# Stores of the first product issued by ScalarE on its own DMA queue, behind its copies, in place of SyncE

## The chip, the cores and the metric

The kernel runs on one core of a Trainium2 chip. The metric is the device time of one execution in microseconds; for the kernel before it is the median of 3 runs. TensorE (PE) does the matrix products, VectorE (DVE), ScalarE (ACT) and GpSimd (POOL) the elementwise work, and SyncE (SP) issues most DMAs. Each engine works through its own list of instructions in order and meets the others only at semaphores. DMAs are issued on three queues here: SP's (q1 in the profile), ACT's (q10) and POOL's (q0); all three are served by the same 16 DMA engines.

## The reference, cut to what matters

The layer has an attention and convolution part and then an expert-retrieval feed-forward part ("PEER"), for 1024 tokens of width 1024. Only the second matters for the change:

```python
q = (xb @ w_q).reshape(T, PEER_HEADS, 2, PEER_QDIM // 2)
s = einsum('thpc,hpkc->thpk', q, sub_keys)
top_s, top_i = top_k(s, 16)                    # per head and half
best_s, best_c = top_k(sums of pairs, 16)      # ids = i1 * 128 + i2, one of 16384 experts
g = softmax(best_s)
act = gelu(einsum('td,thkd->thk', xb, u_tab[ids]), approximate=False)
out = einsum('thk,thkd->td', g * act, v_tab[ids])
```

Each token picks 128 rows (8 heads, 16 each) of two tables U and V of 16384 x 1024 float32 (64 MB each).

## The kernel before, in words

The first half of the tokens (four tiles of 128) and the second half are treated differently. For tile 0 the chosen rows of U are gathered and multiplied on DVE (`gather_dot` on POOL, `dot` on DVE, L1257). For tiles 1 to 3 PE computes the product with all of U, which is called the first product or `hidden` here, and it is written to DRAM; later POOL gathers single elements of it. For the second half PE computes products with all of U and all of V in the last stage (`group`), and the chosen weights come in as a dense tensor `gates`, built by one-hot products in the stage of the first product.

The stage of the first product runs from about 750 to 1457 us. It goes over 32 blocks B of 512 experts, and each block over 4 quarters of the contraction, so Q runs from 0 to 127. For one quarter:

- SP loads 512 KB of U into one of 4 slots of `xraw` (`load_x(Q)`, L386), once DVE has read the slot for quarter Q - 4 (`lx_ready`).
- ACT copies it to a rounded half `hx` (`high_u`, L750); it waits for that load and for PE to have used the buffer four quarters ago. DVE subtracts for the remainder `lx` (`low_wide`, L1087).
- PE does 3 x 2 x 3 = 18 matmuls (`hidden_quarter`, L1592) into three PSUM banks, one for each token tile. Banks go around in 4 slots over the blocks.
- Behind the last quarter of a block ACT copies the three banks to slots of `hst`, 4 slots of 128 x 512 float32 (`evict`, L767). Before it writes a slot it waits for that slot's last store to land (`hst_out`). With 3 tiles a block and 4 slots, the first copy of a block needs a store of the block before the last, and the second and third copies need the first and second store of the last block.
- `store_hidden(B)` on SP (L391 to L399) then waits for each copy (`h1_free`) and issues one 256 KB store for each slot to `hidden` in DRAM. For the last block the copies go to `hlast` and the stores count on `hlast_out` (L397).

The order of SP's list is: for each B, `load_x` of quarters 4B+7 to 4B+10, then `store_hidden(B)`. At B = 0 it also stores `x_rows` (2 x 2 MB) ahead of the stores. At B = 29 it waits, behind the stores, for all stores of `gates` and then loads `xh` and `xl` back (L439, L440, 2 MB each), ahead of the load of the last quarter, Q = 127. At B = 31 it loads two slots of `u_raw`, waits for all `hst` stores, loads the first `gt` (which lies over `hst`), stores `hlast`, and goes on to the loads of the last stage (`load_group`, L451 to L463).

From Q = 21 to Q = 115 there is a second thread of work in the same quarters, the one-hot products of `gates`: every three quarters there are two hot blocks n (`hot_quarter(n)` = 21 + 3n/2). DVE writes `marks` (L1199), ACT a plain copy (`plain`, L798), POOL a scaled copy (L514), PE multiplies them behind its quarter (`hot_block`, L1578, 8 matmuls for each of two PSUM banks), and ACT reads the two banks (`gather`, L787). PE's next hot block waits until ACT has read the banks. Every fourth hot block (Q = 25, 31, 37, ... 115) ACT issues a 2 MB store of `gates` on its own queue (L791), whose pieces are 512 bytes long. From Q = 41 on POOL gathers 128 times 128 rows of U (512 KB each, L542) into 3 slots, and DVE multiplies them (L1257) between its `lx`.

ACT's list for quarter Q is: if it ends a block, the three `evict`; `split_quarter(Q + 4)`, which is `high_u(Q + 4)` and at times an exponential; at times `selected`; `gather(n)` and `plain(n + 2)` for hot blocks; at times a gelu.

Of the kernel before, what the change touches and what calls it, by code (L numbers as in the profile page):

```python
# [5 lines left out]
P = 128  # L6
# [37 lines left out]
PT = HT - 1  # L44
HSLOTS = 4
# [7 lines left out]
NB = NKEY // 4  # L53
WIDTH = 4 * P
KQ = 2
QB = DK // KQ
# [65 lines left out]
def quarter_of_step(k):  # L122
    return next(Q for Q in range(QUARTERS) if picks_done(Q) > k)


def stores(slot):
    return len(range(slot, (NB - 1) * PT, HSLOTS))
# [6 lines left out]
def hot_quarter(n):  # L134
    return 21 + n * 3 // 2
# [6 lines left out]
def quarter_of_dot(k):  # L142
    return next(Q for Q in range(QUARTERS) if dots_done(Q) > k)
# [10 lines left out]
def decoder_block(nc, x, xT, w_in, w_out, w_q, keysT, uT, uX, u_tab, v_tab, ffn_g, consts, params, final_g, out):  # L154

    gates = nc.dram_tensor("gates", (NG, P, HALF // SUB, GC, SUB), F32, kind="Internal").ap()
    hidden = nc.dram_tensor("hidden", (PT * P, PITCH), F32, kind="Internal").ap()
# [12 lines left out]
    def at(offset, name, shape, dt=F32):  # L170

        with ExitStack() as there:
            if offset:
                there.enter_context(nc.sbuf_tensor(f"below_{name}", [P, offset // 4], F32))
            return there.enter_context(nc.sbuf_tensor(name, shape, dt))

    def sem(name):
        return ctx.enter_context(nc.semaphore(name))

    with ctx:  # L180
# [48 lines left out]
        hst = at(HN + 16384, "hst", [P, HSLOTS, WIDTH])  # L229
# [31 lines left out]
        hlast = at(0, "hlast", [P, PT, WIDTH])  # L261
# [40 lines left out]
        def sems(names):  # L302
            return [sem(n) for n in names.split()]
# [16 lines left out]
        hx_ready, lx_ready, x_used, h1_ready, h1_free = sems("hx_ready lx_ready x_used h1_ready h1_free")  # L320
        hst_out = [sem(f"hst_out{n}") for n in range(HSLOTS)]
# [3 lines left out]
        xt_in, xt_ready, dot_read, dot_done, hlast_out = sems("xt_in xt_ready dot_read dot_done hlast_out")  # L325
# [30 lines left out]
        def _(sp):  # L356
# [18 lines left out]
            def load_wq(m):  # L375
                if m >= 2:
                    sp.wait_ge(wql_ready, m - 1)
                sp.dma_start(wqbuf[:, m % 2, :, :], w_q[m]).then_inc(wq_in_slot[m % 2], 16)

            def load_x(Q):  # L380
                if Q >= QB:
                    sp.wait_ge(lx_ready, Q - QB + 1)
                else:
                    sp.wait_ge(xl_ready, 2 * DK)
                b, r = divmod(Q, QB)
                sp.dma_start(xraw[:, r, :, :], uX[b, :, r * KQ:(r + 1) * KQ, :]).then_inc(xraw_in[r], 16)  # L386

            def load_gates(g):
                sp.dma_start(gt[:, :, :, :], gates[g]).then_inc(g_in, 16)

            def store_hidden(B):  # L391
                for n in range(PT):
                    e = B * PT + n
                    sp.wait_ge(h1_free, e + 1)
                    dst = hidden[n * P:(n + 1) * P, B * WIDTH:(B + 1) * WIDTH]
                    if B == NB - 1:
                        sp.dma_start(dst, hlast[:, n, :]).then_inc(hlast_out, 16)  # L397
                    else:
                        sp.dma_start(dst, hst[:, e % HSLOTS, :]).then_inc(hst_out[e % HSLOTS], 16)  # L399

            load_wq(0)
            load_wq(1)
            sp.wait_ge(wo_ready, NT)
# [10 lines left out]
            for B in range(NB):  # L414
                for Q in range(QB * (B + 1) + 3, min(QB * (B + 2) + 3, QUARTERS)):
                    load_x(Q)
                if B == 0:
                    sp.dma_start(x_rows[0], xh[1][:, :, :].bitcast(F32)).then_inc(x_out, 16)
                    sp.dma_start(x_rows[1], xl[1][:, :, :].bitcast(F32)).then_inc(x_out, 16)
                if B == X_BLOCK:  # L420

                    sp.wait_ge(rows_out, 16)
                    sp.wait_ge(sel_ready, FIRST_PICKS)
                    sp.dma_start(uring[1][:, :], h_rows[:, 0, :]).then_inc(xt_in, 16)
                    sp.dma_start(uring[2][:, :], ffn_g.partition_broadcast(P)).then_inc(xt_in, 16)
                if B == NB - 1:
                    for c in range(2):
                        sp.wait_ge(lx_ready, QUARTERS - QB + c + 1)
                        sp.dma_start(u_raw[:, c, :], uT[c]).then_inc(u_in[c], 16)

                    for slot in range(HSLOTS):
                        sp.wait_ge(hst_out[slot], 16 * stores(slot))
                    load_gates(0)
                store_hidden(B)
                if B == hot_quarter(HT * BLOCKS - 1) // QB + 1:
                    for b in range(2):
                        sp.wait_ge(gates_out[b], 16 * (HALF // SUB // 2))
                    sp.wait_ge(hot_scaled, HT * BLOCKS + RAW)
                    sp.dma_start(xh[1][:, :, :].bitcast(F32), x_rows[0]).then_inc(x_back, 16)  # L439
                    sp.dma_start(xl[1][:, :, :].bitcast(F32), x_rows[1]).then_inc(x_back, 16)  # L440
                    sp.wait_ge(gp_ready, HT * BLOCKS * HQ + ROWS_CREDIT)
# [150 lines left out]
        def _(act):  # L592
# [148 lines left out]
            def high_u(Q):  # L741
                B, r = divmod(Q, QB)
                act.wait_ge(xraw_in[r], 16 * (B + 1))
                if Q == 2:
                    act.wait_ge(ks_ready, 2 * HP)
                elif B and r == QB - 1:
                    act.wait_ge(h1_ready, B * PT)
                elif B:
                    act.wait_ge(x_used, (B - 1) * (QB - 1) + r + 1)
                nc.scalar.copy(hx[r][:, :, :], xraw[:, r, :, :]).then_inc(hx_ready, 1)  # L750
# [10 lines left out]
            def evict(B, n):  # L761
                e = B * PT + n
                act.wait_ge(h1_ready, e + 1)
                if B < NB - 1 and e >= HSLOTS:
                    act.wait_ge(hst_out[e % HSLOTS], 16 * (e // HSLOTS))
                dst = hlast[:, n, :] if B == NB - 1 else hst[:, e % HSLOTS, :]
                nc.scalar.copy(dst, ps[:, e % HSLOTS, :]).then_inc(h1_free, 1)  # L767

            def exps(i):
                act.wait_ge(best_ready, i + 1)  # L770
                nc.scalar.activation(best[:, :, :], best[:, :, :], ACT.Exp).then_inc(exp_ready, 1)

            def selected(i):
                act.wait_ge(selT_ps, i + 1)
                if i < HT:
                    nc.scalar.copy(selI[:, i, :, :, :], ps[:, 6, 0:2 * P].rearrange("p (d b t) -> p b d t", d=2, b=BLOCKS))
                    nc.scalar.copy(selG[:, i, :], ps[:, 6, 2 * P:3 * P]).then_inc(selT_ready, 1)
# [23 lines left out]
            def split_quarter(Q):  # L801
                if Q < QUARTERS:
                    high_u(Q)
                for p in range(NT):
                    if quarter_of_step(p * STEPS_PICK + 6) == Q - 3:
                        exps(p)
# [15 lines left out]
            def split_u(g, c):  # L822
                act.wait_ge(u_in[c % 2], 16 * (g * (GC // 2) + c // 2 + 1))
                nc.scalar.copy(uh[:, c % 2, :, :].rearrange("p k e -> p (k e)"), u_raw[:, c % 2, :]).then_inc(uh_ready, 1)

            for Q in range(QUARTERS):
                if Q == QUARTERS - 1:
                    for c in range(2):
                        act.wait_ge(x_used, (NB - 1) * (QB - 1) + c + 1)
                        split_u(0, c)  # L830
                if Q % QB == QB - 1:
                    for n in range(PT):
                        evict(Q // QB, n)
                split_quarter(Q + QB)
                for i in range(HT):
                    if quarter_of_step((TURNED[i] + 1) * STEPS_PICK - 1) + 1 == Q:
                        selected(i)
                if Q == hot_quarter(0) - 2:
                    act.wait_ge(rows_out, 16)
                    for n in range(ROWS):  # L840
                        plain(*divmod(n, BLOCKS))
                for n in range(HT * BLOCKS):
                    if hot_quarter(n) == Q:
                        gather(n)
                        if n + ROWS < HT * BLOCKS:
                            plain(*divmod(n + ROWS, BLOCKS))
                for c in range(DOT_CHUNKS):
                    if quarter_of_dot((c + 1) * PER_GROUP - 1) + 1 == Q:
                        gelu_values(c)
# [879 lines left out]
```

## Time and profile before

| | us |
|---|---|
| median of 3 runs (2947.22 to 2948.15) | 2948.07 |
| the profiled execution | 2946.86 |
| its span | 2945.0 |
| PE busy | 2793.1 (95%) |
| DVE busy | 2343.9 (80%) |
| ACT busy | 976.2 (33%) |
| POOL busy | 1602.0 (54%) |
| bytes moved by DMA | 685.16 MB, 233 GB/s on average |

The busy shares are averages over stages with different limits. In a view of waits, "A <- B: total, times, longest" says that A's engine sat idle before that instruction until B released it. Landing is the time from a DMA's issue to its last byte's semaphore.

### The profile page before, as it was taken

The page shows a single profiled execution, that of the slowest core. Times are in us where ns is not written, and L with a number is a line of the kernel's source. Part 1 is how long each engine was busy: PE and PEld are TensorE (multiplying, and loading weights), DVE is VectorE, ACT ScalarE, POOL GpSimd, SP SyncE. Part 2 cuts the span into 40 slices and gives each one's busy share as a digit, 9 for nine tenths or more (in the row PEclk, how much of TensorE's full clock was granted, in tenths as well). Part 3 has the DMA queues.
Part 4 walks back from the last instruction along what each step waited for, and adds up shares of the span by engine and source line. Part 5 has one row for each costly group of instructions (what it writes and reads, how often), then busy time and mean ns, then how long its engine had stood idle before and what let it go on. Part 6 is the DMA issues. An engine that isn't in the chain of part 4 may idle for free.

```text
span 2945.0 us, 33748 instructions
## 1 busy us (share of the span) xinstructions
PE 2793.1 (95%) x12016; PEld 2145.6 (73%) x12016; DVE 2343.9 (80%) x3821; ACT 976.2 (33%) x1335; POOL 1602.0 (54%) x1235
## 2 busy tenths in 40 slices
PE   7999689999799999999889999999999999999998
PEld 3546544688588888788667777777777777777776
DVE  2786943577999788888578988888889888888886
ACT  2014242311245656666222232322323223222233
POOL 1999500011012556665357777777777777777640
PEclk9999589999899999999989999999999999999999
DMA  3110010212346999999988888889889888888883
GB/s 122 36 50 30 29 43 0 79 42 81 128 163 194 316 324 344 329 349 325 368 329 298 313 297 305 317 296 313 302 300 319 294 307 310 301 315 291 314 293 139
DMA packets 253976, 685.16 MB, mean 233 GB/s; under 512 B 31984, under 2 KB 97648, under 8 KB 248432
## 3 DMA queue, kind: packets, MB, share of 16 engines
q0 software_dynamic: 104448, 335.81, 33.2%
q1 hardware_dynamic: 83568, 313.65, 29.6%
q10 hardware_dynamic: 65792, 33.56, 4.0%
q8 instruction: 95, 1.56, 0.2%
q14 instruction: 73, 0.60, 0.1%
HBM read 611.60 MB, written 71.30 MB: 232 GB/s over the span
## 4 chain that ended last, share of the span: by engine, by line
PE 57%; DVE 25%; DMA 7%; issue 4%; DVEq 3%; POOL 2%; ACT 2%; SPq 0%; ACTq 0%; POOLq 0%
PE ps L1627 21%; PE ps L1619 14%; PE ps L1550 6%; DVE ps L1240 6%; DMA vring<-in_u_tab,idsA 5%; PE ps L1592 4%; DVE hnT L921 4%; PE ps L1478 3%; PE ps L1387 2%; DVE ul L1213 2%; DVE lx L1087 2%; DVE vring L1257 2%; DMA u_raw<-in_uT 1%; DVE wl L1307 1%; PE ps L1347 1%
## 5 line engine op out<-in xcount | busy, mean ns | idle before, releaser
L554 POOL DMA_INDIRECT vring<-in_v_tab,idsA x512 | 553.6, 1081 | 322.1 <-DVE ps L1240 184.4
L1240 DVE SCALAR_TENSOR_TENSOR ps<-vring,hsel,ps 128x1024 f32<-128x1024 f32 x508 | 652.0, 1284 | 16.0 <-DMA vring<-in_v_tab,idsA 0.9
L529 POOL DMA_INDIRECT hsel<-hidden,idsE x384 | 437.4, 1139 | 126.2 <-issue 109.0
L1627 PE MATMUL ps<-vh,wh 128*128 128x512 f32 x1024 | 403.6, 394 | 25.4 <-DVE wl L1307 25.4
L1619 PE MATMUL ps<-xh,uh 128*128 128x512 f32 x1024 | 408.4, 399 | 11.6 <-DVE ul L1213 10.8
L1627 PE MATMUL ps<-vh,wl 128*128 128x512 f32 x1024 | 406.2, 397 | 0.0
L1619 PE MATMUL ps<-xh,ul 128*128 128x512 f32 x1024 | 405.0, 396 | 0.0
L1627 PE MATMUL ps<-vl,wh 128*128 128x512 f32 x1024 | 403.9, 394 | 0.0
L1619 PE MATMUL ps<-xl,uh 128*128 128x512 f32 x1024 | 402.7, 393 | 0.0
L1592 PE MATMUL ps<-hx,xh 128*128 128x512 f32 x768 | 312.5, 407 | 36.1 <-DVE lx L1087 31.9
L859 ACT CAST vh<-v_raw 128x1024 fp32r<-128x1024 f32 x128 | 134.0, 1047 | 604.7 <-PE ps L1627 599.5
L1592 PE MATMUL ps<-lx,xh 128*128 128x512 f32 x768 | 308.2, 401 | 0.0
L1592 PE MATMUL ps<-hx,xl 128*128 128x512 f32 x768 | 306.3, 399 | 0.0
L542 POOL DMA_INDIRECT vring<-in_u_tab,idsA x128 | 179.4, 1401 | 184.4 <-DVE vring L1257 161.6
L514 POOL TENSOR_TENSOR hot<-marks,selG 128x1024 f32<-128x1024 bf16 x64 | 132.1, 2064 | 217.7 <-DVE marks L1199 128.5
L1627 PEld LDWEIGHTS ps<-vh,wh 128*128 128x128 f32 x1024 | 192.9, 188 | 78.3 <-DVE wl L1307 34.3
L1619 PEld LDWEIGHTS ps<-xh,uh 128*128 128x128 f32 x1024 | 192.7, 188 | 72.2 <-DVE ul L1213 28.8
L1318 DVE TENSOR_TENSOR acc<-acc,ps 128x512 f32<-128x512 f32 x256 | 174.9, 684 | 77.5 <-PE ps L1627 77.0
L505 POOL TENSOR_TENSOR wql<-wqbuf,wqh 128x1024 fp32r<-128x1024 f32 x16 | 38.1, 2382 | 352.2 <-ACT wqh L711 352.2
L1627 PEld LDWEIGHTS ps<-vl,wh 128*128 128x128 f32 x1024 | 193.0, 188 | 46.4
L1619 PEld LDWEIGHTS ps<-xh,ul 128*128 128x128 f32 x1024 | 192.5, 188 | 45.5
L1619 PEld LDWEIGHTS ps<-xl,uh 128*128 128x128 f32 x1024 | 192.5, 188 | 44.8
(188 smaller groups left out, 4994.9 us busy)
## 6 DMA issues: line engine op xcount, KB each, us to landing
xraw<-in_uX SPq DMA_DIRECT2D x128, 512.0 KB, 6.6
u_raw<-in_uT SPq DMA_DIRECT2D x128, 512.0 KB, 7.1
v_raw<-in_v_tab SPq DMA_DIRECT2D x128, 512.0 KB, 5.6
gates<-gbuf ACTq DMA_DIRECT2D x16, 2048.0 KB, 23.1
gt<-gates SPq DMA_DIRECT2D x32, 1024.0 KB, 8.0
hidden<-hst SPq DMA_DIRECT2D x93, 256.0 KB, 8.6
wqbuf<-in_w_q SPq DMA_DIRECT2D x16, 512.0 KB, 3.5
vring<-in_v_tab,idsA POOLq DMA_INDIRECT x512, 5.7
```

The costliest lines, as they stand in the source:

```text
L514: nc.gpsimd.tensor_tensor(hot[:, b % ROWS, 1, :, :].rearrange("p (c e) k -> p c e k", e=2), marks[:, b % RAW, 1, :, :, :].rearrange("p c k ...
L529: nc.gpsimd.indirect_dma_start(out=hsel[:, n, k:k + 1], out_offset=None, in_=hidden_items, in_offset=bass.IndirectOffsetOnAxis(ap=idsE[:, ...
L542: nc.gpsimd.indirect_dma_start(out=uring[k % US][:, :], out_offset=None, in_=u_rows, in_offset=bass.IndirectOffsetOnAxis(ap=idsA[:, 0, k:k ...
L554: nc.gpsimd.indirect_dma_start(out=vring[q % VS][:, :], out_offset=None, in_=v_rows, in_offset=bass.IndirectOffsetOnAxis(ap=idsA[:, n, k:k ...
L859: nc.scalar.copy(vh[:, c, :], v_raw[:, c % VR, :]).then_inc(vh_ready, 1)
L921: nc.vector.scalar_tensor_tensor(out=y, in0=ubuf[:, c, bass.ds(k, T)], scalar=par[:, bass.ds(k + CW + c * TAPS, 1)], in1=y, op0=ALU.mult, ...
L1240: nc.vector.scalar_tensor_tensor(out=bank2(6), in0=vring[slot][:, :], scalar=w, in1=bank2(6), op0=ALU.mult, op1=ALU.add).then_inc(cb_done, 1)
L1318: nc.vector.tensor_tensor(dst, dst, ps[:, 2 + k % 4, :], ALU.add).then_inc(op_free, 1)
L1550: last = mm(ps[:, 2 * (m % 2) + half, :], w[:, m % 2, k, :], xx[:, k, :], start=k == 0 and xx is xh[half] and w is wqh, stop=k == DK - 1 a ...
L1592: last = mm(ps[:, e % HSLOTS, :], w[:, k, t0:t0 + P], u[quarter][:, kk, :], start=k == 0 and w is xh[0] and u is hx, stop=k == DK - 1 and ...
L1619: last = mm(ps[:, c % 2, :], w[:, c % 2, k, :], xx[:, k, :], start=k == 0 and w is uh and xx is xh[1], stop=k == DK - 1 and w is ul)
L1627: last = mm(ps[:, 2 + k % 4, :], w[:, c, tt * P:(tt + 1) * P], v[:, c, dh * 512:(dh + 1) * 512], start=c == 0 and w is wh and v is vh, sto ...
```

## The change

The function `store_hidden` moves from SP's list to ACT's, with `act.wait_ge` and `act.dma_start` in place of `sp.wait_ge` and `sp.dma_start`. It is called in ACT's loop over the quarters, at the last quarter of a block, behind the three `evict` and behind `split_quarter(Q + 4)`, ahead of `gather` and `plain`. Sizes, slots, semaphores and the waits of others on them stay. SP's list has no stores of the first product any more.

```diff
-            def store_hidden(B):
-                for n in range(PT):
-                    e = B * PT + n
-                    sp.wait_ge(h1_free, e + 1)
-                    dst = hidden[n * P:(n + 1) * P, B * WIDTH:(B + 1) * WIDTH]
-                    if B == NB - 1:
-                        sp.dma_start(dst, hlast[:, n, :]).then_inc(hlast_out, 16)
-                    else:
-                        sp.dma_start(dst, hst[:, e % HSLOTS, :]).then_inc(hst_out[e % HSLOTS], 16)
...
                         sp.wait_ge(hst_out[slot], 16 * stores(slot))
                     load_gates(0)
-                store_hidden(B)
                 if B == hot_quarter(HT * BLOCKS - 1) // QB + 1:
...
+            def store_hidden(B):
+                for n in range(PT):
+                    e = B * PT + n
+                    act.wait_ge(h1_free, e + 1)
+                    dst = hidden[n * P:(n + 1) * P, B * WIDTH:(B + 1) * WIDTH]
+                    if B == NB - 1:
+                        act.dma_start(dst, hlast[:, n, :]).then_inc(hlast_out, 16)
+                    else:
+                        act.dma_start(dst, hst[:, e % HSLOTS, :]).then_inc(hst_out[e % HSLOTS], 16)
...
                         evict(Q // QB, n)
                 split_quarter(Q + QB)
+                if Q % QB == QB - 1:
+                    store_hidden(Q // QB)
                 for i in range(HT):
```

## Rows read from the trace of the kernel before

**Rows 1.** Windows of core 0; the last three columns: granted clock, DMA share, GB/s.
```profile
945.00:1393.00 448.00, 439.25 (x2326) 372.39 (x2325) 382.24 (x627) 280.36 (x322) 265.23 (x169) 0.99 0.97 328
1393.00:1460.00 67.00, 59.50 (x241) 46.58 (x240) 36.09 (x51) 18.04 (x24) 21.30 (x16) 0.95 0.98 363
```
**Rows 2.** Waits of all engines, 945 to 1393 us: total, times, longest.
```profile
ACT hx L750 <- DMA xraw<-in_uX: 64.2, 29, 8.5
PE ps L1592 <- DVE lx L1087: 4.9, 5, 3.4
PE ps L1578 <- ACT gbuf L787: 2.9, 2, 1.7
ACT hst L767 <- DMA hidden<-hst: 0.9, 1, 0.9
```
**Rows 3.** Waits of PE, 750 to 945 us.
```profile
PE ps L1592 <- ACT hst L767: 3.2, 1, 3.2
```
**Rows 4.** Waits of PE, 1393 to 1460 us.
```profile
PE ps L1592 <- DVE lx L1087: 6.8, 4, 4.7
```
**Rows 5.** Waits of SP's queue over the whole span.
```profile
SPq L386 <- DVE lx L1087: 612.9, 121, 46.7
SPq L399 <- ACT hst L767: 3.9, 3, 1.5
```
**Rows 6.** DMA queues, 1040 to 1180 us: packets, MB, share of 16 engines.
```profile
q1 hardware_dynamic: 6190, 17.83, 37.5%
q10 hardware_dynamic: 17709, 9.03, 22.1%
```
**Rows 7.** Source L791, ACT's stores of gates: issue in ns, and landing.
```profile
L791 ACTq DMA_DIRECT2D gates<-gbuf x16: 366/366/383, 892.2 to 1394.5; - x16
DMA to landing us min/median/max: 10.7/23.1/31.8
```
**Rows 8.** Source L399, SP's stores of hst: landing.
```profile
DMA to landing us min/median/max: 4.3/8.6/19.7
```
**Rows 9.** Timeline of ACT, 1092 to 1132 us: start, us, instruction, idle before.
```profile
1093.89 0.37 ACTq L791 DMA_DIRECT2D gates<-gbuf  x1
...
1104.28 1.05 ACT L750 CAST hx<-xraw 128x1024 fp32r<-128x1024 f32 x1 [2.11 <-DMA xraw<-in_uX]
...
1124.83 1.56 ACT L767 COPY hst<-ps 128x512 f32<-128x512 f32 x3
...
1127.21 2.13 ACT L787 COPY gbuf<-ps 128x512 f32<-128x512 f32 x2
```
**Rows 10.** Timeline of PE around 1134 us.
```profile
1134.14 1.95 PE L1578 MATMUL ps<-hot 128*128 128x128 f32 x16
```
**Rows 11.** Timeline of SP, 740 to 1500 us.
```profile
1113.51 1.67 SPq L399 DMA_DIRECT2D hidden<-hst  x3
...
1419.59 1.42 SPq L399 DMA_DIRECT2D hidden<-hst  x3
1422.40 0.32 SPq L439 DMA_DIRECT2D xh<-x_rows  x1
```
**Rows 12.** Timeline of ACT, 780 to 812 us.
```profile
808.67 1.07 ACT L767 COPY hst<-ps 128x512 f32<-128x512 f32 x2 [7.58 <-DMA hidden<-hst]
```
**Rows 13.** Timeline of ACT, 1380 to 1465 us.
```profile
1444.23 1.05 ACT L750 CAST hx<-xraw 128x1024 fp32r<-128x1024 f32 x1 [15.35 <-DMA xraw<-in_uX]
...
1460.24 0.59 ACT L863 ACTIVATE hg<-ps 128x512 f32<-128x512 f32 x1
```
**Rows 14.** The chain that ended last, in order of time.
```profile
1422.40 12.92 DMA vring<-in_u_tab,idsA
...
1437.77 15.55 PE ps L1592 x54
...
1454.37 4.83 DMA v_raw<-in_v_tab
...
1516.95 5.60 PE ps L1619 x24
```

## The prediction, made before the changed kernel was run

> **What bounds the kernel now.** The change touches only the stage of the first product, 750 to 1457 us, and its hand-over to the last stage, so I read that stage: first the busy times of its stretches, then who waits for whom in it, then the DMA queues, then the order of time on ACT, SP and PE. From 945 to 1393 us PE is busy for 439.25 of 448 us, at a granted clock of 0.99, and the DMA engines are 0.97 busy at 328 GB/s [rows 1]. So PE sets the pace there and DMA is close behind it. The waits of the same stretch show what is left to gain on PE: 4.9 us for DVE's `lx`, 2.9 us for ACT's reading of the gates' banks, 0.9 us for ACT's copies to `hst` [rows 2]. That is 8.7 us, and none is a wait for a store itself. ACT's one wait for a store to land is 0.9 us; its waits for U are 64.2 us, hidden so long as PE has work [rows 2]. Earlier, PE waited once for an eviction, 3.2 us [rows 3]. From 1393 to 1460 us PE waited 6.8 us for `lx`, one wait 4.7 us long [rows 4].
>
> The reader should look at SP next. Its 612.9 us of waiting ahead of the loads of U are waits for DVE's `lx`, and its waits ahead of the stores are 3.9 us in three places in all [rows 5]. SP never held a load back for a copy by more than 1.5 us; it is the stores that are late behind the loads. The three copies that ACT had finished before 1104.28 us were stored from 1113.51 us on [rows 9, 11].
>
> **What goes from SP.** 96 stores and their waits. An SP without them issues its loads at the same times, since what ends last ahead of a load is `lx`: 0 us. The waits of 3.9 us bound the gain at 3.9; no loss is in it, since nothing is added there. I take 0. One step of SP does move: at the end it no longer waits for the last copies, so the first `v_raw` loads need not wait for 1454.37 us; they cost 4.83 us until landing, in the chain that ended last [rows 14]. But ACT's first gelu began at 1460.24 us [rows 13], and it also needs PE's first product of the last stage: PE could start that no earlier than its last matmuls of the stage before ended, 1437.77 + 15.55 = 1453.3 us, plus the last copy of 0.6 us, and 24 such matmuls take 5.60 us [rows 14]: 1459.5 us. So at most 0.7 us comes back from 4.83; I take -0.5.
>
> **What comes to ACT.** 96 issues. ACT's own issue of a DMA takes 0.366 us [rows 7]: 96 x 0.366 = 35.1 us, 1.1 us in each block. Cover: from 945 to 1393 us ACT is busy 280.36 of 448 us [rows 1] and sits idle for loads of U [rows 2] and for PE. Behind the three issues wait `gather` and `plain`, and PE waits for these at its next hot block; before, that wait was 2.9 us in all [rows 2]. If the cover were gone it would cost 1.1 us a block where hot blocks run (24 blocks), 26 us; the added semaphore waits are for copies that ACT itself has just made. The place most without slack is worked out below, so here 0.
>
> **Stores that start earlier.** At the start of the stage ACT's second copy of block 1 waited 7.58 us for a store of block 0 [rows 12], which SP had issued behind a late load and two 2 MB stores. On ACT's queue it goes out at once and that wait ends. PE paid 3.2 us of it [rows 3]. What is late next: DVE's `lx`, which has its own list to work through (its top-16 scans and picks) and sets PE's start again some ten quarters later, well before 945 us. Ends 0 and -3.2, value 0.
>
> **Stores behind gates on one queue.** This is the new dependence. ACT's queue holds the 2 MB stores of gates, with landings of 10.7 to 31.8 us (median 23.1) [rows 7], where SP's stores land in 4.3 to 19.7 (median 8.6) [rows 8]. The queue moved 9.03 MB from 1040 to 1180 us, SP's 17.83 MB [rows 6]. 21 of SP's stores of 0.262 MB, 5.5 MB, now change over: 14.5 MB in 140 us, 104 GB/s, near a third of 328. That fits, but with little room.
>
> A store meets gates at every second gates store, Q = 37, 49, ... 109 and 25, that is 8 times: gates is issued two quarters ahead of the block's end. The worst case can be followed at 1093.89 us [rows 9]. Should its landing be the longest, 31.8 us, it lands at 1125.7. ACT's stores of the block come behind it (from 1105.3, when the copy of U at 1104.28 is done). At a third of 328 GB/s one takes 2.4 us, so they land at 1128.1 and 1130.5. The next block's second and third copies need them; they ran within 1124.83 + 1.56 us [rows 9]. The third would start at 1130.5 rather than 1125.8, then come one copy of U and three issues, and the reading of the gates' banks, before at 1127.21 with 2.13 us for two banks, would start at 1131.1 + 1.0 + 1.1 = 1133.2 and free the first bank at 1134.3. PE's next hot block began at 1134.14 [rows 9, 10]. So 4.7 us of delay fit into ACT's slack but for some 0.2 us. And gates lands earlier than before, as SP's three stores of 1113.51 no longer compete with it. Eight times 0 to 0.2 gives 0 to 1.6; I take +1. If the slack isn't there each meeting costs up to 4.7 + 1.1 = 5.8: 46 us at the far end.
>
> **The end of the stage.** The last store of gates is issued at 1394.5 us [rows 7] and now has three hst stores ahead of it: 3 x 2.4 = 7.2 us. SP waits for its landing before it loads `xh` and `xl` back (issued at 1422.40) [rows 11], and the last quarter of U comes behind these: ACT waited 15.35 us for it, until 1444.23 us [rows 13]. So +7.2 at most. Against it, three stores stood just ahead of these loads in SP's queue, from 1419.59 us [rows 11], another 7.2 us that go. With the engines 0.98 busy [rows 1], the order changes and the sum of bytes doesn't. I take +1.
>
> The Trainium skill speaks against any gain from this. "DMA: Bandwidth & Descriptors", section "Issuing engines are not separate DMA queues", says that DMAs from several engines run on the same 16 DMA engines and that spreading them saves only the sequencer's issue time. The trace agrees as far as it goes, since SP's issue time is on no path and the DMA engines are nearly full with three queues [rows 1, 5]; by this rule the time would stay at 2948.1, which is rival 1. Its section "Queues, rings and completion order" says that an engine takes turns between queues by packets and works each in order; that is the ground on which a store would sit behind gates, and no run here has yet shown it.
>
> **The sum.** 0 + 0 - 0.5 + 0 + 1 + 1 = +1.5 us. On the profiled execution's 2946.86 us (span 2945.0) this gives 2948.4; that execution lay 1.2 us below the median of the runs, so on 2948.07 the forecast is 2949.6.
>
> **Rivals.**
> 1. The queue doesn't matter, nothing moves: 2948.1. For it: PE near its own pace [rows 1]. Against: the new meeting with gates.
> 2. Slower: ACT's queue becomes the bound. Its pieces are small and it gets through less than a third, gates lands later than 31.8 us, evictions wait for `hst_out` and PE waits for ACT. It decides once a gates store lands later than about 32 us after its issue, where ACT's slack ends. With 1.3 us past the slack at each of the 8 meetings, and 2 us of the end's 7.2: 8 x 1.3 + 2 = +12, 2960. For it: 104 GB/s of a share of 109, a 31.8 us landing already there [rows 7]. Against: SP's queue gives up the same bytes.
> 3. Faster: the order of the transfers relieves the end. The gather issued at 1422.40 took 12.92 us [rows 14] beside `xh` and `xl`; with these loads later it takes nearer 8, and DVE's `lx` releases PE up to 4.7 us sooner [rows 4]; with half of the 4.9 us before it [rows 2], -7: 2941. Against: the last quarter of U (1444.23) then binds in its place.
>
> **Chances.** The forecast 0.44, rival 1 0.10, rival 2 0.26, rival 3 0.20. 0.2% is 5.9 us, about what a measurement of this kernel can tell from no change. The forecast and rival 1 fall within it: same 0.54; faster 0.20; slower 0.26. The forecast's own range is 2945 to 2954. Taking in rivals 2 and 3 up to their values, and leaving out what lies beyond, gives 2941 to 2960.
>
> **What would show it.** Right: SP's waits ahead of its loads still name `lx`; in the waits of 945 to 1393 us ACT's `hst` line waits for `hidden<-hst` a few times, up to some 5 us, and PE's waits for ACT stay below 5 us in all; the 7.58 us wait near 808 us is gone and PE at 945 us is where it was; landings of the stores spread from about 4 to some 25 us. Rival 2: PE waits for `hst` or `gbuf` by more than 10 us, and q10 is never empty. Rival 3: PE's wait for `lx` after 1393 us falls below 2 us and the last quarter of U lands no later than 1444. Wrong altogether: an issue on ACT that takes microseconds because gates' pieces fill its queue, or a different start of the last stage than 1454 +- 3 us.

## The result, and the profile after

The changed kernel takes 2960.9 us (median of 8 runs, 2954.36 to 2967.95) against 2947.73 us (8 runs) before: ratio 1.0046, interval 1.0034 to 1.0057. It is slower by 13.2 us, where +1.5 was forecast, and 0.9 us above the upper end of the range. The profiled execution took 2959.16 us, its span is 2957.3 us; before these were 2946.86 and 2945.0.

The stretch of [rows 1], by window in the changed kernel (the columns are PE, PEld, DVE, ACT and POOL busy, then granted clock, DMA share and GB/s):

```profile
945.00:1393.00 448.00, 426.26 (x2241) 363.14 (x2240) 368.04 (x612) 271.28 (x309) 259.16 (x163) 0.97 0.94 319
```

In the same 448 us PE is busy for 13.0 us less and issued 85 matmuls fewer, at a granted clock of 0.97 instead of 0.99, and DMA is less busy too, 0.94 instead of 0.97. So over the stretch the DMA engines are not what got scarcer. The waits of this stretch, which answer [rows 2]:

```profile
DVE vring L1258 <- DMA vring<-in_u_tab,idsA: 74.8, 43, 9.6
...
ACT gbuf L786 <- issue: 37.0, 6, 9.3
...
PE ps L1579 <- ACT gbuf L786: 21.4, 5, 6.1
...
ACT hx L739 <- DMA xraw<-in_uX: 1.9, 1, 1.9
...
PE ps L1593 <- ACT hst L756: 0.3, 1, 0.3
```

Before, PE waited 2.9 us for ACT's reading of the gates' banks (L787, now L786), twice; now 21.4 us in five waits. ACT itself stood idle for 37.0 us ahead of that reading, in six places, and the profile gives "issue" as the cause: no semaphore held it. The wait for a store to land (`ACT hst <- DMA hidden<-hst`, 0.9 us before) is gone altogether, and so are PE's 4.9 us for `lx`. The sum of PE's waits goes up by 18.5 - 4.9 - 0.6 = 13.0 us.

The stores now, by their source line, as [rows 8] gave them for SP: issue in ns (min, median, max), and landing.

```profile
L766 ACTq DMA_DIRECT2D hidden<-hst x93: 326/472/9598, 781.3 to 1453.3; - x93
DMA to landing us min/median/max: 2.0/6.2/18.0
```

The median issue takes 0.47 us (on SP it took 0.48), but the longest 9.6 us. One place, in ACT's timeline:

```profile
1160.60 0.38 ACTq L790 DMA_DIRECT2D gates<-gbuf  x1
1161.08 1.05 ACT L797 CAST hot<-marks 128x1024 f32<-128x1024 bf16 x1 [0.50 <-DVE marks L1200]
...
1167.61 0.59 ACT L756 COPY hst<-ps 128x512 f32<-128x512 f32 x1 [0.80 <-PE ps L1593]
1167.69 9.36 ACTq L766 DMA_DIRECT2D hidden<-hst  x1
1168.09 1.05 ACT L739 CAST hx<-xraw 128x1024 fp32r<-128x1024 f32 x1
1177.09 1.01 ACTq L766 DMA_DIRECT2D hidden<-hst  x2
1178.19 1.94 ACT L786 COPY gbuf<-ps 128x512 f32<-128x512 f32 x2 [9.05 <-issue]
```

And the chain through it, from the view in order of time:

```profile
1167.61 0.60 ACT hst L756
1168.20 0.94 ACTq L766
1169.14 7.95 issue
1177.09 0.51 ACTq L766
...
1178.19 1.06 ACT gbuf L786
1179.25 0.14 issue
1179.38 3.58 PE ps L1579 x16
1182.97 8.32 PE ps L1593 x36
1191.29 1.78 PE ps L1579 x16
```

The reader is to see this: the gates store's own issue takes 0.38 us. The first DMA that ACT issues behind it, 7.1 us later, takes 9.36 us. SP issued two loads in that time, at 1169.98 and 1176.35 us, in 0.33 us each, so it is ACT's issue alone that is held. Everything in ACT's list behind it waits: the reading of the gates' banks starts at 1178.19, and PE's hot block, due at 1173.5, begins at 1179.38. Having been idle, PE then runs its 16 hot matmuls in 3.58 us; the next 16 take 1.78 us. So this held issue costs PE the wait of 5.9 us and 1.8 us of slower pace. The windows ahead of the wait, over the first 4 us of work behind it, and after that show the granted clock (the third last column) at 1.00, 0.54 and 1.00; 0.54 is near the lower of TensorE's two levels, 1.2 of 2.4 GHz:

```profile
1150.00:1173.00 23.00, 23.00 (x126) 19.72 (x125) 18.73 (x45) 11.81 (x14) 14.23 (x10) 1.00 0.96 318
1179.00:1183.00 4.00, 3.62 (x17) 3.65 (x18) 4.00 (x6) 3.87 (x5) 0.00 (x0) 0.54 1.03 364
1183.00:1195.00 12.00, 12.00 (x62) 10.06 (x61) 8.04 (x13) 8.24 (x9) 6.63 (x5) 1.00 0.91 327
```

Long first issues stand at 1030.72 (7.06 us), 1104.41 (2.22), 1167.69 (9.36), 1239.58 (9.60) and 1311.49 (7.36). At the other three of the 8 meetings the first issue took 0.33 to 0.70 us. Setting the first matmul of each quarter against the same one before, PE is 2.8 us ahead at quarter 52, and then the difference jumps at quarters 53 (+6.3), 77 (+6.2), 89 (+7.7), and 101 to 102 (+5.7): quarters just behind the held issues. Between the jumps it hardly moves, but for -3.2 at 59 to 63 and -7 at 82 to 85, where the kernel before had stalls of its own (a wait of 3.4 us for `lx` until 1216.19, and a granted clock of 0.50 in the 2 us behind it, among them). The four jumps add up to 25.9 us. About half of that is hidden in the difference of the two kernels, by the lead of 2.8 us and by the stalls of the kernel before, and 13.0 us are left at quarter 116.

The other stretches: the 7.58 us wait of [rows 12] is gone and PE is 6.5 us ahead at quarter 9; at quarter 21, where DVE's `lx` leads again, it is 0.5 us behind, and from quarter 28 on it is ahead once more, by 2.8 us from quarter 34 to 52. At the end of the stage the last gates store landed at 1433.4 us, SP issued `xh` at 1433.45 ([rows 11]: 1422.40), and the last quarter of U reached ACT at 1452.40 after a wait of 11.03 us ([rows 13]: 1444.23, after 15.35). PE is 13.0 us late at quarter 116, 15.6 at quarter 127, and the kernel ends 12.3 us late; 3.3 us come back in the last stage, and I have not taken apart where.

### The profile page after: what moved, and what is told of

Its sections match the earlier page's. It is cut to its first block, busy times and chain, and to the rows that moved or that the text cites. A ratio compares the mean times of both kernels' runs of the same rounds, so it can differ in the third digit from the quotient of the medians.

```text
span 2957.3 us, 33748 instructions
## 1 busy us (share of the span) xinstructions
PE 2790.7 (94%) x12016; PEld 2146.6 (73%) x12016; DVE 2342.5 (79%) x3821; ACT 978.7 (33%) x1335; POOL 1598.9 (54%) x1235
## 4 chain that ended last, share of the span: by engine, by line
PE 63%; DVE 24%; DMA 4%; issue 4%; DVEq 3%; ACT 2%; POOL 1%; ACTq 0%; SPq 0%; POOLq 0%
PE ps L1628 21%; PE ps L1620 14%; PE ps L1593 8%; PE ps L1551 6%; DVE ps L1241 6%; DVE hnT L922 4%; PE ps L1479 3%; DMA vring<-in_u_tab,idsA 3%; PE ps L1388 2%; PE ps L1579 2%; DVE ul L1214 2%; DVE lx L1088 1%; DVE wl L1308 1%; PE ps L1348 1%; PE ps L1443 1%
## 5 line engine op out<-in xcount | busy, mean ns | idle before, releaser
L1258 DVE SCALAR_TENSOR_TENSOR vring<-vring,ps 128x1024 f32<-128x1024 f32 x128 | 154.5, 1215 | 101.6 <-DMA vring<-in_u_tab,idsA 101.4
## 6 DMA issues: line engine op xcount, KB each, us to landing
gates<-gbuf ACTq DMA_DIRECT2D x16, 2048.0 KB, 20.6
```

Of the source, the lines that this page charges most:

```text
L1258: nc.vector.scalar_tensor_tensor(out=row, in0=row, scalar=1.0, in1=bank2(6), op0=ALU.mult, op1=ALU.mult, accum_out=hsel[:, 0, k:k + 1]).th ...
```

## The experiments

The theory from here on (A): ACT's instruction that issues a DMA is held up while too many pieces of an earlier DMA stand in its queue, and what is behind it in ACT's list is held with it. The rivals: B, the plain cost of 1.1 us a block for issuing on ACT; C, the order and sharing of the transfers. Ratios are to the kernel before, timed alongside, with a 95% interval; they can differ by some 0.1% from the ratio of the medians. Waits and windows come from one profiled execution of each kernel.

**Stores of the meeting blocks back on SP.** `store_hidden` stands in both lists, and

```diff
+MEET = [B for B in range(NB) if B % 3 == 0 and 6 <= B <= 27]
 # SP
+                if B in MEET:
+                    store_hidden(B)
 # ACT
-                if Q % QB == QB - 1:
+                if Q % QB == QB - 1 and Q // QB not in MEET:
                     store_hidden(Q // QB)
```

> Only the stores of the 8 blocks whose end comes two quarters behind a store of gates (B = 6, 9, ... 27) go back to SP; the other 24 blocks stay on ACT. Theory A, ACT's issue is held up while the pieces of a gates store stand in its queue: the issues of 7 to 10 us go, PE's 21.4 us of waiting for ACT's gbuf copies falls below 5, and the time is that of the kernel before within 3 us (2945 to 2951). Rival B, the plain cost of issuing on ACT (1.1 us a block): three quarters of the loss stay, some +10, 2957. Rival C, order and sharing of the transfers rather than the issue: about half stays, 2954.

Measured: 2946.44 us, ratio 0.9999 (0.9988 to 1.0009). With 24 of the 32 blocks on ACT nothing is lost: no first issue in the stretch takes over 1.3 us, and PE does not wait for the banks there at all. Rival B falls (it had 2957), and rival C, which had 2954, did not come either. The whole loss belongs to 24 of the 96 stores.

**Only the meeting blocks on ACT.** The same with `in` and `not in` exchanged.

> The other way round: only the stores of the 8 blocks that meet gates are on ACT, 24 blocks on SP as before. Theory A: all of the loss is there, +10 to +14 us, 2958 to 2962, with about four first issues of 7 to 10 us. Rival B: a quarter of the loss, +3, 2951. Rival C: about half, 2954.

Measured: 2987.43 us (4 runs), ratio 1.0134 (1.0113 to 1.0156): +41 us, three times the loss of the whole change. The direction is theory A's, its size is not. The waits of 945 to 1393 us in this kernel:

```profile
ACT gbuf L801 <- issue: 50.8, 6, 12.3
PEld ps L1594 <- issue: 38.4, 6, 10.7
PE ps L1594 <- ACT gbuf L801: 36.0, 6, 10.3
```

Here all six meetings in this stretch (and one more later) are held, for 3.7 to 12.1 us, 53 us of first issues in all where the changed kernel has 37. PE's lateness jumps behind seven meetings, by 53 us together, against 25.9 behind four. In both comparisons some 12 us are hidden again by stalls that only the kernel before had. So what the holds cost by themselves is twice what they cost in the changed kernel, and not three times. The mechanism is the same, but more meetings are held, and some for longer.

**The block ahead of each meeting too.** In the kernel before, the block that ends two quarters ahead of the gates store is stored by SP some 6 to 12 us after its copies, so that at most meetings its stores are still on their way when the gates store is issued; in the changed kernel they have left by then. So, against the experiment before this one:

```diff
-MEET = [B for B in range(NB) if B % 3 == 0 and 6 <= B <= 27]
+MEET = [B for B in range(NB) if B % 3 != 1 and 5 <= B <= 27]
```

> Only the 8 blocks that meet gates on ACT gave +41 us, all blocks on ACT +13. Here the blocks that meet gates (B = 6, 9, ...) and the blocks one ahead of them (B = 5, 8, ...) are on ACT, the others on SP. If the difference is that a late store on SP of the block ahead slows the draining of the gates store, and so lengthens the hold: 2957 to 2965, like the changed kernel. If it is something else in the mix of queues: 2975 or more.

Measured: 2958.86 us, ratio 1.0039 (1.0024 to 1.0053), the changed kernel's time, as expected. The neighbour's stores thus make the difference between the two times. That they do it by slowing the draining of the gates store is borne out in part. With 24 stores on ACT they landed up to 6.8 us behind the gates store's issue. The pieces of gates that were still to move when the first hst store was issued, by the packets of queue q10, were 15,570 over the last seven meetings there, 13,730 in the changed kernel and 12,900 here. But most of that stands at two meetings (2363 against 1457 and 838, and 1884 against 960 and 743), and others were held longer with no more pieces to move, so the rest of the difference is open.

**All stores two quarters later.**

```diff
-                if Q % QB == QB - 1:
-                    store_hidden(Q // QB)
+                if Q == QUARTERS - 1:
+                    store_hidden(NB - 1)
...
+                if Q % QB == 1 and Q > QB:
+                    store_hidden(Q // QB - 1)
```

> All stores on ACT as in the changed kernel, but issued two quarters later, at the end of ACT's list for quarter 4B + 5, where a gates store is some 20 us old; only the last block's go out at once. Theory A: no issue over 2 us, PE's waits for gbuf under 5 us, the time within 3 us of the kernel before, 2945 to 2951. Rival B: nothing changes against the changed kernel, 2961. Rival C: the same bytes stand in the same queue, so 2955 to 2961; and if a slot's store now lands too late, ACT's hst copies wait for it, 2 us or more each.

Measured: 3017.22 us, ratio 1.0231 (1.0212 to 1.0249). The expectation was wrong through an error of mine in the placing. Gates stores go out every six quarters, at Q mod 4 = 1 and 3 in turn. Moving the hst stores from 3 to 1 takes those of the meeting block away from its gates store, but puts those of the block ahead directly behind that same gates store, 0.5 us after, and it brings the other half of the gates stores, which had some 16 to 20 us to the next hst store, into a meeting at some 8 us. It still speaks: the eight first issues that come 0.5 us behind take 5.1 to 16.8 us (the longest is in ACT's timeline below), and the evictions two quarters later then come too late for PE (46.6 us of waits for `hst` from 945 to 1393 us). Not all of that is the hold: in the same stretch ACT's evictions also waited 39.5 us for stores to land.

```profile
1341.04 0.38 ACTq L790 DMA_DIRECT2D gates<-gbuf  x1
...
1341.54 18.03 ACTq L766 DMA_DIRECT2D hidden<-hst  x3
1359.67 1.04 ACT L739 CAST hx<-xraw 128x1024 fp32r<-128x1024 f32 x1 [17.10 <-issue]
```

**Stores behind gather and plain.** The call moves down within the same quarter.

```diff
                 split_quarter(Q + QB)
-                if Q % QB == QB - 1:
-                    store_hidden(Q // QB)
...
                             plain(*divmod(n + ROWS, BLOCKS))
+                if Q % QB == QB - 1:
+                    store_hidden(Q // QB)
```

> The changed kernel with the three issues behind gather and plain of the same quarter in place of ahead of them. The queue, the bytes and the meeting are the same; the hold of 7 to 10 us now falls where PE waits for ACT's next reading of the banks about one quarter later. Theory A with the loss made by what stands behind the held issue: long issues stay (somewhat shorter, being 3 us later), PE's waits for gbuf fall from 21.4 us to below 8, 2944 to 2952. If the loss came from the queue itself: 2961 still.

Measured: 2973.37 us, ratio 1.0091 (1.0078 to 1.0105). Wrong, for the same reason: where Q mod 4 = 3, ACT's `gather` issues a gates store itself, and the hst stores now follow it by 0.5 us. The first issues at the meetings that I meant to ease took 0.3 to 4.8 us, those at the new ones 5.2 to 17.4 us, as here (three issues merged):

```profile
991.85 0.38 ACTq L790 DMA_DIRECT2D gates<-gbuf  x1
...
992.62 16.75 ACTq L766 DMA_DIRECT2D hidden<-hst  x3
1009.48 1.04 ACT L739 CAST hx<-xraw 128x1024 fp32r<-128x1024 f32 x1 [15.83 <-issue]
```

Whether a hold at a harmless place in ACT's list is free was not shown by it.

**Long pieces.** The changed kernel with gates as `(HALF // SUB, P, NG, GC, SUB)` in DRAM:

```diff
-                    act.dma_start(gates[:, :, m, :, :].rearrange("g p c t -> p g (c t)"),
-                                  gbuf[m % 2][:, :, :].rearrange("p (g c) t -> p g (c t)", c=GC)).then_inc(gates_out[m % 2], 16)
+                    act.dma_start(gates[m].rearrange("p g c t -> p (g c t)"),
+                                  gbuf[m % 2][:, :, :].rearrange("p k t -> p (k t)")).then_inc(gates_out[m % 2], 16)
```

> The changed kernel, with gates laid out in DRAM so that ACT's 2 MB stores go out as one run of 16 KB for each partition instead of 4096 pieces of 512 bytes, and each 1 MB load of gt in the last stage reads 2048 pieces of 512 bytes instead of 128 long ones. If the number of pieces in the queue is what holds the issue up: no issue over 2 us, and the stage of the first product ends at 1454 us or earlier, +-3. If it is the number of bytes ahead: the issues of 7 to 10 us stay and the stage ends near 1469. The last stage may get slower by its loads of gt, by 0 to 20 us, so the stage's end decides and not the total.

The loads of `gt` in the last stage then read pieces of 512 bytes in place of long ones, which the cut above leaves out.

Measured: 2971.97 us (5 runs), ratio 1.0087 (1.007 to 1.0104). The issues of hst stores in this kernel, in ns:

```profile
L766 ACTq DMA_DIRECT2D hidden<-hst x93: 326/445/1342, 781.4 to 1458.6; - x93
```

Gates lands in 11.8 us there (median of 16).

No issue takes over 1.34 us. That alone doesn't say pieces rather than bytes, since the gates store drains faster here and at four of the 8 meetings it had landed before the first hst store was issued. The packets that queue q10 moved between a gates store's issue and that of the first hst store settle it, in the changed kernel (1304.40 to 1311.49 us), in this one (1162.88 to 1167.63), and in the one with pieces of 1 KB below (1358.08 to 1365.23):

```profile
q10 hardware_dynamic: 1577, 0.81, 37.9%
...
q10 hardware_dynamic: 43, 0.70, 34.6%
...
q10 hardware_dynamic: 739, 0.76, 29.7%
```

Of the store's 2.1 MB, 1.3 to 1.4 MB were thus still to move each time: 2519 pieces in the first, 85 in the second, 1309 in the third. The hst issue took 7.36, 0.33 and 0.33 us. It is the number of pieces, not of bytes. But the stage ended some 20 us late all the same, against my 1454, and the same execution was no later than that at its end (18.8 us above the profiled one of before), so the loads of `gt` are not what cost. For that there is the next one.

**Long pieces in the kernel before.** The same edit, all stores on SP.

> The kernel before (all stores on SP) with the same long pieces of gates as the experiment on the changed kernel, where the long issues went and the stage still ended 20 us late. Theory A1: long pieces cost by themselves, since 2 MB that go out at once slow the gathers and the loads of U beside them: this kernel is as late, 2965 to 2975. Theory A2: the lateness comes from stores on ACT's queue: this kernel stays at 2947 +-4, or a few us above by its loads of gt.

Measured: 2968.19 us (6 runs), ratio 1.0062 (1.0049 to 1.0075; by the medians 1.0076). Long pieces cost by themselves. The profiled execution was the slowest of the six, 2984.04 us, so its waits are likely above the usual:

```profile
PE ps L1578 <- ACT gbuf L787: 20.6, 5, 6.1
...
ACT hst L767 <- DMA hidden<-hst: 17.2, 6, 5.0
```

With SP's stores, which are issued late, ACT's evictions now wait for them to land, 17.2 us in six places, and PE for ACT. Gates in long pieces landed in 11.0 us (median) here where [rows 7] has 23.1. Over all, hst stores landed no later for it (median 8.3 us against 8.6), but the six that were waited for took 10.8 to 16.2 us; all had been issued 3 to 4 us ahead of a gates store. In the changed kernel with long pieces there is no such wait; PE waited 13.0 us for `lx` and 10.6 us for `gbuf` in short waits (2.3 us at most). What makes these I leave open.

**Pieces of 1 KB.** The changed kernel with gates as `(NG // 2, P, HALF // SUB, 2, GC, SUB)`, so 2048 pieces instead of 4096. `gt` is read in pieces of 512 bytes here too.

> The changed kernel with gates stored in 2048 pieces of 1 KB instead of 4096 of 512 bytes (and gt read in pieces of 512 bytes). If an issue is held until the number of pieces still in the queue is below some bound: the eight first issues behind a gates store are held for clearly less, 0 to 4 us instead of 7 to 10, and PE's waits for gbuf fall from 21.4 to below 12 us. If the hold goes with bytes: as in the changed kernel, several of 7 to 10 us. The time may be above that of the changed kernel for the other reason that the long pieces showed, 2955 to 2972.

Measured: 2945.9 us, ratio 0.9997 (0.9984 to 1.001), 15 us below the changed kernel with the stores where they were.

```profile
ACT gbuf L787 <- issue: 9.1, 6, 4.6
...
PE ps L1580 <- ACT gbuf L787: 1.4, 1, 1.4
```

The profile gives "issue" here too, for shorter. The longest issue takes 3.3 us, and PE's waits for the banks fall from 21.4 to 1.4 us. Half the pieces with the same bytes end the loss. No single count of pieces at which an issue is held comes out of the runs: 1309 pieces of 1 KB held none, 1258 held one for 3.3 us, and in the changed kernel 1457 of 512 bytes held one for 2.2 us and some 2500 to 2800 held four for 7.1 to 9.6 us.

**Pieces of 1 KB in the kernel before.**

> The kernel before, stores on SP, with gates in pieces of 1 KB. No hst store is in ACT's queue, so the hold can't show. If 1 KB pieces are neutral by themselves: 2942 to 2950, and then the changed kernel with 1 KB pieces (2946) owes its 15 us to shorter holds alone. If they help or cost by themselves: below 2940 or above 2952.

Measured: 2946.63 us, ratio 0.9997 (0.9987 to 1.0006). They are neutral there, so the 15 us of the one before come from the stores on ACT's queue, and the shorter holds are what changed there.

**Gates behind the stores.** The changed kernel, with `store_gates(n)` cut out of `gather(n)`:

```diff
-                if (b + 1) * HOT % SUB == 0:
+                if (b + 1) * HOT % SUB == 0 and hot_quarter(n) % QB == QB - 1:
+                    store_gates(n)
...
                     store_hidden(Q // QB)
+                for n in range(HT * BLOCKS):
+                    if (n + 1) * HOT % SUB == 0 and hot_quarter(n) % QB == 1 and hot_quarter(n) + 2 == Q:
+                        store_gates(n)
```

> All hst stores on ACT as in the changed kernel, but the gates stores of Q = 25, 37, ... 109 are issued two quarters later, just behind the three hst stores of that block, so none of them stands ahead of a store by less than four quarters (21 us). Theory A (the hold on issues costs the time): no issue over 3 us, PE's waits for gbuf below 5 us, 2940 to 2950. Rival C (order and sharing of transfers): 2955 or more, the same bytes in the same queues.

Measured: 2938.24 us (5 runs), ratio 0.9966 (0.9953 to 0.9978; by the medians 0.9975): faster than both kernels. Rival C had 2955 or more, with the same bytes in the same queues, and falls. A hst store now follows a gates store by some 16 to 23 us, and none is held over 2.54 us. Its window, in the slowest of the five executions (2944.73 us):

```profile
945.00:1393.00 448.00, 442.65 (x2353) 376.50 (x2352) 386.56 (x631) 280.32 (x320) 267.19 (x169) 1.00 0.96 332
```

And its hst stores by their line, issue in ns, then landing:

```profile
L766 ACTq DMA_DIRECT2D hidden<-hst x93: 326/457/2538, 781.6 to 1434.8; - x93
DMA to landing us min/median/max: 2.0/5.2/11.1
```

PE is busy 442.65 of the 448 us of [rows 1], where it was 439.25, with 332 GB/s instead of 328.

**The same gates stores, with hst stores on SP.**

The function `store_gates` and the condition in `gather` are those of the last experiment.

```diff
                 split_quarter(Q + QB)
+                for n in range(HT * BLOCKS):
+                    if (n + 1) * HOT % SUB == 0 and hot_quarter(n) % QB == 1 and hot_quarter(n) + 2 == Q:
+                        store_gates(n)
```

> The kernel before, all hst stores on SP, with only the gates stores of Q = 25, 37, ... 109 issued two quarters later, at the place that they have in the version with all hst stores on ACT that came out 0.34% faster than before. If the later gates store alone brings that gain: 2936 to 2941. If it takes both (stores on ACT and no meeting): 2943 to 2950, no difference from before.

Measured: 2947.54 us, ratio 1.0004 (0.9988 to 1.002). The later gates store brings nothing by itself; the gain takes both.

**Both remedies.** Gates behind the stores and pieces of 1 KB.

> Both remedies together: gates stores of Q = 25, 37, ... issued behind the hst stores two quarters later, and pieces of 1 KB. With no meeting left the shorter hold has nothing to win, so 2936 to 2942, as with the later gates store alone (2938). If the pieces of 1 KB bring something of their own, beside the hold: 2930 to 2935. If they cost, as pieces of 16 KB did: 2943 or more.

Measured: 2948.37 us (11 runs), ratio 1.0000 (0.9988 to 1.0013). It was expected at 2936 to 2942. That is the expectation's last branch, that the pieces cost (2943 or more). Pieces of 1 KB take away the gain of 0.34%, though they were neutral in the kernel before. PE waited 6.8 us for `lx` from 945 to 1393 us here and 3.7 us in the version with short pieces, which is a part of it in one execution each. Why, is open, and it makes me careful with the gain: it stands for that one version, in five runs.

## Why the prediction was wrong, point by point

- **What goes from SP: right.** SP's waits ahead of its loads still name `lx`. The sum left out the stores of `hlast` in SP's list (L397), ahead of which SP waited another 6.2 us: the 3.9 us of [rows 5] are those of L399 alone. Nothing hung on it but the step of `v_raw`, which was issued 5.7 us ahead of PE's end of the stage where before it came 1.1 us behind it. ACT's first gelu of the last stage came 15.2 us later than before where the stage had ended 15.6 us later: 0.4 us came back, -0.5 was taken.
- **What comes to ACT: the step that failed.** It took 0.366 us an issue from the gates stores [rows 7], whose queue is empty when they are issued, and multiplied, and put the term at 0. That price holds for the stores that meet no gates store (the kernel with 24 blocks on ACT loses nothing), but at five meetings the first issue took 2.2 to 9.6 us, 35.6 us together, and PE lost 25.9 us behind four of them, of which 13.0 us were left at quarter 116. The bound of 26 us was made of the same 0.366 and could not hold a 9.6. The prediction had the mechanism as a clause in its last paragraph, "an issue on ACT that takes microseconds because gates' pieces fill its queue", without a price or a chance. It should have been a rival: the 4096 pieces of each gates store could be read from the code.
- **Stores that start earlier: right in the mechanism.** The wait near 808 us went, PE gained 4.8 us there and had given it back by quarter 21. The value 0 was a little short: PE stood 2.8 us ahead at 945 us, where the prediction had it "where it was".
- **Stores behind gates on one queue: the right place, the wrong mechanism.** The meeting at the 8 blocks is where the loss is. But no eviction waited for a landing from 945 to 1393 us; the stores landed in 6.2 us (median) against 8.6. The slack of 4.7 us worked out from [rows 9, 10] was somewhat too large: holds of 7.06, 9.36, 9.60 and 7.36 us became PE waits of 4.40, 5.87, 6.13 and 3.87 us, so 2.7 to 3.5 us were covered. What the sum left out is that PE comes back from the wait at a lower pace (1.8 us more for the hot block at 1179.38, at a granted clock of 0.54). The far end it gave, 5.8 us a meeting if the slack isn't there, is near the size of one jump by luck, since it was made of another cause.
- **The end of the stage: sign right, size short, mechanism not seen.** PE lost 2.6 us more between quarters 116 and 127; +1 was taken. But the last gates store, with three hst stores ahead of it, landed in 25.6 us where before it took 27.9 us; `xh` was late because everything was. What grew is PE's waiting for `lx`, 9.3 us against 6.8, and why is open.
- **Rival 2** had the time (2960) and the place, with a price of 1.3 us at each of 8 meetings; in truth some 6 us at each of four, half of it hidden by what the kernel before lost itself. Its sign appeared, PE's waits for `gbuf` above 10 us, but its cause did not: gates stores landed in 20.6 us (median) and 27.8 at most, never later than the 32 us that it named, and no eviction waited for a landing in the stretch. It was right by its number only.
- **The Trainium skill.** The prediction weighed the Trainium skill's "DMA: Bandwidth & Descriptors", section "Issuing engines are not separate DMA queues": spreading DMAs over engines saves the sequencer's issue time only. The section calls that time usually small beside the DMA; here it is what was lost, up to 9.6 us an issue on ACT. The Trainium skill's "Perfetto Trace Analysis", section "DMA Instruction — HWDGE (DVE, Sync)", says that the profiled time of such an instruction starts when its semaphores are satisfied and ends behind the point where all descriptors have been generated, and that more descriptors can be generated than fit in the descriptor buffer. A long issue could be read so, but the trace differs on which instruction shows it: the gates store with its 4096 pieces took 0.38 us and the small store behind it 9.36.

## What to carry to other kernels

Before a DMA moves to a compute engine's queue, look at what else that engine issues, and count its pieces: the price of an issue is not the median of those seen on an empty queue, and what pays is everything behind it in the engine's list. In this kernel the large store in small pieces did best when issued behind the small stores and not ahead of them; where the order can't be had, pieces twice as long were enough here. And when two periodic streams share a queue, write down both periods before choosing an offset: twice a move that took some stores out of a meeting put others 0.5 us behind a gates store.

## What the runs showed of the hardware that I had not expected

- An issue on ACT's queue is held by the pieces of the DMA ahead, not by its bytes: behind 4096 pieces of 512 bytes by 0.33 to 9.6 us in the changed kernel, where it comes 6.9 to 10.6 us after (up to 12.1 us with 24 stores on ACT), and up to 17.4 us when it comes 0.4 us after; behind 2048 pieces of 1 KB up to 3.3 us; behind runs of 16 KB at most 1.34 us.
- The hold falls on the next DMA and not on the large one, which is issued in 0.38 us. It ends before the large one lands: in the changed kernel at 1177.05 us, and that gates store landed at 1184.8. By the packets of its queue some 1110 of its pieces were left then; at the other long holds it was 436 to 1248, so no common count ends a hold either. What exactly is full is not shown.
- The same 2 MB land in 23.1 us (median) in pieces of 512 bytes and in 11.0 us in long pieces, both on a queue without other stores, and the kernel with the faster transfer was slower by 0.62%.
